# A third raw buffer for the down-projection's slabs, and the gates' DRAM table in the activation table's order

**Trace summary.** One profiled execution on the slowest core, in us unless ns is written; L12 is line 12 of the kernel. 1 busy time (PEld: TensorE's weight loads), 2 busy tenths in 40 slices (PEclk: granted clock), 3 DMA queues, 4 the chain that ended last, 5 costly groups with the idle time before them and its releaser, 6 DMA issues.

```text
span 3982.6 us, 60470 instructions
## 1 busy us (share of the span) xinstructions
PE 3900.5 (98%) x21569; PEld 3384.7 (85%) x21569; DVE 2836.7 (71%) x3790; ACT 1329.8 (33%) x1577; POOL 2275.2 (57%) x1162
## 2 busy tenths in 40 slices
PE   6999999999999999999999999999999999999998
PEld 5888888888887888888999999999987877788886
DVE  7555555566614459996777777777428999999999
ACT  3233332342213222234444444444322332333332
POOL 7344333444452345457888777786007777777772
PEclk9999999999999999999999999999999999999999
DMA  6555555543441236777888888875558999999995
GB/s 244 192 190 194 197 197 197 195 149 143 167 160 68 111 108 231 246 268 216 243 237 243 241 243 240 240 218 135 198 182 344 370 383 366 376 375 383 389 367 227
DMA packets 394063, 943.24 MB, mean 237 GB/s; under 512 B 104136, under 2 KB 202456, under 8 KB 327928
## 3 DMA queue, kind: packets, MB, share of 16 engines
q1 hardware_dynamic: 185816, 593.08, 41.4%
q0 software_dynamic: 88064, 176.47, 14.3%
q10 hardware_dynamic: 120096, 172.59, 12.5%
HBM read 846.85 MB, written 263.97 MB: 279 GB/s over the span
## 4 chain that ended last, share of the span: by engine, by line
PE 38%; issue 31%; POOL 14%; DVE 9%; DMA 4%; DVEq 2%; ACT 1%; POOLq 1%; ACTq 0%; SPq 0%
POOL wlo L761 13%; PE bank L1646 8%; PE bank L1647 8%; PE bank L1648 8%; PE bank L1703 3%; DVE wlo L1732 3%; PE bank L1704 3%; PE bank L1705 3%; DVE res L2358 3%; DMA raw<-in_weights 3%; DVE res L2377 1%; DVEq L2356 1%; PE bank L1365 1%; PE bank L1367 1%; PE bank L1366 1%
## 5 line engine op out<-in xcount | busy, mean ns | idle before, releaser
L761 POOL TENSOR_TENSOR wlo<-raw,whi 128x1024 fp32r<-128x1024 f32 x296 | 769.6, 2620 | 991.9 <-ACT whi L943 462.3
L823 POOL DMA_INDIRECT gates_d<-sel_g,place_u x384 | 752.6, 1960 | 198.2 <-DMA gates_d<-sel_g,place_u 104.6
L1365 PE MATMUL bank<-h_hi,whi 128*128 128x512 f32 x1712 | 675.1, 394 | 2.8 <-POOL wlo L761 1.6
L1367 PE MATMUL bank<-h_hi,wlo 128*128 128x512 f32 x1712 | 667.7, 390 | 0.0
L1366 PE MATMUL bank<-h_lo,whi 128*128 128x512 f32 x1712 | 667.2, 390 | 0.0
L1703 PE MATMUL bank<-whi,ew_hi 128*128 128x512 f32 x1408 | 552.3, 392 | 22.9 <-DVE wlo L1732 20.7
L1704 PE MATMUL bank<-wlo,ew_hi 128*128 128x512 f32 x1408 | 550.0, 391 | 0.0
L1705 PE MATMUL bank<-whi,ew_lo 128*128 128x512 f32 x1408 | 549.9, 391 | 0.0
L1646 PE MATMUL bank<-h_hi,p_hi 128*128 128x256 f32 x1600 | 453.8, 284 | 3.4 <-ACT h_lo L1272 3.2
L1648 PE MATMUL bank<-h_hi,p_lo 128*128 128x256 f32 x1600 | 453.6, 284 | 0.0
L1647 PE MATMUL bank<-h_lo,p_hi 128*128 128x256 f32 x1600 | 453.6, 283 | 0.0
(11 more groups left out here) (330 smaller groups left out, 7999.4 us busy)
## 6 DMA issues: line engine op xcount, KB each, us to landing
raw<-in_weights SPq DMA_DIRECT2D x338, 1024.0 KB, 5.4
v_rows_d<-in_weights ACTq DMA_DIRECT2D x96, 1024.0 KB
x_raw<-in_weights SPq DMA_DIRECT2D x50, 1024.0 KB, 5.3
parts_d<-in_weights SPq DMA_DIRECT2D x32, 1024.0 KB
v_rows_d<-in_weights SPq DMA_DIRECT2D x32, 1024.0 KB
gates_d<-zeros SPq DMA_DIRECT2D x32, 768.0 KB, 10.4
act_d<-mt ACTq DMA_DIRECT2D x128, 192.0 KB
act_in<-act_d SPq DMA_DIRECT2D x64, 384.0 KB, 8.6
```

The source lines that it names most:

```text
L761: pool.tensor_tensor(wlo[slot][:, part], raw[slot][:, part], whi[slot][:, part].bitcast(F32), ALU.subtract).then_inc(lo_made, 1)
L823: pool.indirect_dma_start(out=places_d, out_offset=bass.IndirectOffsetOnAxis(ap=place_u[:, t, k:k + 1], axis=0), in_=sel_g[:, t, k:k + 1], ...
L1365: pe.matmul(bank[:, :], whi[slot][:, cols], rhs_hi[:, c, :], start=c == 0, stop=False)
L1367: last = pe.matmul(bank[:, :], wlo[slot][:, cols], rhs_hi[:, c, :], start=False, stop=c == DC - 1)
```

**Starting point.**

- median time: 3986.04 us
- profiled execution: time / span: 3984.34 / 3982.6 us
- TensorE matmul busy: 3900.5 us (98%)
- VectorE busy: 2836.7 us (71%)
- ScalarE busy: 1329.8 us (33%)
- GpSimd busy: 2275.2 us (57%)
- slab loads into `raw`, whole kernel: 338 of 1024 KB, median 5.4 us to landing
- loads of gathered rows: 128, median 9.3 us to landing

**Task.**

```python
def peer_ffn(h, w_q, sub_keys, u_table, v_table):
    q = (h @ w_q).reshape(b, s, PEER_HEADS, 2, PEER_HALF)
    sc = jnp.einsum('bsrch,rckh->bsrck', q, sub_keys).astype(jnp.float32)
    ...
    top_sc, pos = lax.top_k(cand, PEER_TOPK)
    experts = jnp.take_along_axis(cand_idx, pos, axis=-1)
    gates = jax.nn.softmax(top_sc, axis=-1)
    ...
        u = u_table[ek]
        act = jax.nn.gelu(jnp.einsum('btd,btrkd->btrk', hk, u).astype(jnp.float32))
        w = (gk * act).astype(hk.dtype)
        return jnp.einsum('btrk,btrkd->btd', w, v_table[ek])
...
        h = layer_norm(alpha * h + ffn + ple, ln2_g[i], ln2_b[i])
```

**Modification.** A third raw buffer (`raw2`, in space beside the gathered parts) is used in turn for the down-projection's slabs, each buffer with its own semaphore; a slab's load waits for the low part of the slab three before it. The loops over the pairs on SyncE's and ScalarE's queues are written out. The gates' table is stored by partition first, as the activations' table is, so that two of its blocks lie in one run of 3 KB per partition; VectorE computes the scatter's addresses for that order with a few more operations.

```diff
+V_RAWS = 3
...
-    part_row = [w(f"part{i}", [P, PART_W], 32 + 2.5 * i) for i in range(ROWS)]
+    part_row = [w(f"part{i}", [P, PART_W], 30 + 2.5 * i) for i in range(ROWS)]
+    v_raw = raw + [w("raw2", [P, SL], 40)]
...
-    gates_d = dram("gates_d", [SB, 4, P, SD])
+    gates_d = dram("gates_d", [SB, P, 4, SD])
...
-                sp.dma_start(gate_in[q // 2][:, at, :], gates_d[bass.ds(sbn, 1), at].rearrange("a b p t -> p (a b) t")
+                sp.dma_start(gate_in[q // 2][:, at, :], gates_d[bass.ds(sbn, 1), :, at, :].rearrange("a p b t -> (a p) b t")
                              ).then_inc(aux_landed[q], 16)
...
-            def expert_slab(J, m):
-
-                c, k = V_SLABS[m]
-                sp.dma_start(raw[m % 2][:, :],
-                             weights[bass.ds(AT_V + 8 * J + 4 * k + c, 1), :, :].rearrange("a p n -> (a p) n")
-                             ).then_inc(raw_landed[m % 2], 16)
+            def expert_slab(n, landed):
+
+                c, k = V_SLABS[n % 8]
+                sp.dma_start(v_raw[n % V_RAWS][:, :],
+                             weights[bass.ds(AT_V + 8 * (n // 8) + 4 * k + c, 1), :, :].rearrange("a p n -> (a p) n")
+                             ).then_inc(landed, 16)

             def load_expert_slab(J, m):
-                sp.wait_ge(dve_lo_made, U_LATE + 8 * J + m - 1)
-                expert_slab(J, m)
+                n = 8 * J + m
+                if n >= V_RAWS:
+                    sp.wait_ge(dve_lo_made, U_LATE + n - V_RAWS + 1)
+                expert_slab(n, v_landed[n % V_RAWS])
...
-            with sp.Fori(0, PAIRS - 2) as J:
+            for J in range(PAIRS - 2):
                 expert_pair(J, True, True)
...
-            with act.Fori(0, PAIRS // 2 - 1) as j:
-                for z in range(2):
-                    expert_pair(2 * j + z, 1 - z, False)
-            expert_pair(PAIRS - 2, 1, False)
+            for J in range(PAIRS - 1):
+                expert_pair(J, (J + 1) % 2, False)
...
-            dve.scalar_tensor_tensor(place_f[:, :, :], sel_i[:, 0:TD, :], float(NK), sel_j[:, 0:TD, :], ALU.mult, ALU.add)
+            dve.tensor_copy(pos[:, 0:TD, :], sel_i[:, 0:TD, :])
+            dve.drain()
+            dve.tensor_scalar(pos_a[:, 0:TD, :], pos[:, 0:TD, :], 2, None, ALU.logical_shift_right)
+            dve.tensor_scalar(pos_b[:, 0:TD, :], pos[:, 0:TD, :], 3, None, ALU.bitwise_and)
+            dve.drain()
+            dve.tensor_copy(pos_af[:, 0:TD, :], pos_a[:, 0:TD, :])
+            dve.tensor_copy(pos_bf[:, 0:TD, :], pos_b[:, 0:TD, :])
+            dve.drain()
+            dve.scalar_tensor_tensor(place_f[:, :, :], sel_j[:, 0:TD, :], 4.0, pos_bf[:, 0:TD, :], ALU.mult, ALU.add)
+            dve.drain()
+            dve.scalar_tensor_tensor(place_f[:, :, :], pos_af[:, 0:TD, :], float(4 * P), place_f[:, :, :], ALU.mult,
+                                     ALU.add)
             dve.drain()
```

More of the change, by code:

```diff
@@ L404, in build_trunk @@
     dve_lo_made = sm("dve_lo_made")
+    v_landed = [sm(f"v_landed{i}") for i in range(V_RAWS)]
     x_raw_landed = [sm("x_raw_landed0"), sm("x_raw_landed1")]
@@ L576, in _ @@
                 for z in range(4):
-                    sp.dma_start(gates_d[bass.ds(4 * j + z, 1)].rearrange("a b p t -> p (a b) t"),
+                    sp.dma_start(gates_d[bass.ds(4 * j + z, 1)].rearrange("a p b t -> (a p) b t"),
                                  zeros[:, :].unsqueeze(1).to_broadcast([P, 4, SD])).then_inc(zeros_laid, 16)
@@ L654, in _ @@
             load_late(U_LATE)
-            def expert_slab(J, m):
-                c, k = V_SLABS[m]
-                sp.dma_start(raw[m % 2][:, :],
-                             weights[bass.ds(AT_V + 8 * J + 4 * k + c, 1), :, :].rearrange("a p n -> (a p) n")
-                             ).then_inc(raw_landed[m % 2], 16)
+            def expert_slab(n, landed):
[3 more added lines that the diff above has]
+                             ).then_inc(landed, 16)
             def load_expert_slab(J, m):
-                sp.wait_ge(dve_lo_made, U_LATE + 8 * J + m - 1)
-                expert_slab(J, m)
+                n = 8 * J + m
+                if n >= V_RAWS:
+                    sp.wait_ge(dve_lo_made, U_LATE + n - V_RAWS + 1)
+                expert_slab(n, v_landed[n % V_RAWS])
             sp.wait_ge(dve_lo_made, U_LATE)
-            expert_slab(0, 1)
+            expert_slab(1, raw_landed[1])
             AUX_AT = {3: 0, 6: 1, 7: 2, 9: 3}
@@ L814, in _ @@
             low_parts(2, (AT_U + U_PLAIN) // 2)
-            places_d = gates_d.rearrange("a b p t -> (a b p t)").unsqueeze(1)
+            places_d = gates_d.rearrange("a p b t -> (a p b t)").unsqueeze(1)
             pool.wait_ge(places_made, 1)
@@ L1326, in expert_pair @@
                 for m in range(7 if last else 8):
-                    slot = (m + 1) % 2
-                    act.wait_ge(raw_landed[slot], 16 * (RAW_V + 4 * J + (m + 1) // 2 + 1))
+                    n = 8 * J + m + 1
+                    slot, raw_n = n % 2, v_raw[n % V_RAWS]
+                    if n < 2:
+                        act.wait_ge(raw_landed[n], 16 * (RAW_V + 1))
+                    else:
+                        act.wait_ge(v_landed[n % V_RAWS], 16 * ((n - 2) // V_RAWS + 1))
                     act.wait_ge(v_done, V_AT[8] * J + V_AT[m] + 1)
@@ L1331, in expert_pair @@
                         part = slice(half * HALF, (half + 1) * HALF)
-                        act.activation(whi[slot][:, part], raw[slot][:, part], copy).then_inc(hi_made, 1)
+                        act.activation(whi[slot][:, part], raw_n[:, part], copy).then_inc(hi_made, 1)
                     if last:
@@ L2196, in weighted_lo, with low_part_of @@
                 tt(lo[:, at, :], ew[:, at, :], hi[:, at, :].bitcast(F32), ALU.subtract).then_inc(ew_made, 1)
-            def low_part_of(n, slot):
+            def low_part_of(n, slot, raw_at):
                 dve.wait_ge(hi_made, HI_LATE + 2 * n + 2)
-                tt(wlo[slot][:, :], raw[slot][:, :], whi[slot][:, :].bitcast(F32), ALU.subtract).then_inc(dve_lo_made, 1)
+                tt(wlo[slot][:, :], raw_at[:, :], whi[slot][:, :].bitcast(F32), ALU.subtract).then_inc(dve_lo_made, 1)
             def low_part(J, m):
-                low_part_of(U_LATE + 8 * J + m, m % 2)
+                n = 8 * J + m
+                low_part_of(U_LATE + n, n % 2, v_raw[n % V_RAWS])
             def first_weights(q):
@@ L2300, in fast_pair @@
                 else:
-                    low_part_of(0, 0)
+                    low_part_of(0, 0, raw[0])
                     dve.drain()
@@ L2330, in _ @@
             for n in range(1, 3):
-                low_part_of(n, n % 2)
+                low_part_of(n, n % 2, raw[n % 2])
             for p in range(8):
-                low_part_of(3 + p, (3 + p) % 2)
+                low_part_of(3 + p, (3 + p) % 2, raw[(3 + p) % 2])
                 if p % 2 == 1:
@@ L2336, in _ @@
             dve.drain()
-            low_part_of(U_LATE - 1, (U_LATE - 1) % 2)
+            low_part_of(U_LATE - 1, (U_LATE - 1) % 2, raw[(U_LATE - 1) % 2])
             low_part(0, 0)
```

**Estimate beforehand.** The prediction took TensorE to bound the down-projection, from 3000 us on. Its sum was 3986 - 12 (waits on slabs) - 2 (end of the kernel) + 1 (added operations and code) = 3973 us, range 3963 to 3984.

**After the run.** About level: a run takes 0.32% less time than it did.

The changed kernel takes 3970.82 us (median; 3967.29 to 3974.03) against 3982.6 us for the kernel before, timed beside it. The ratio is 0.9968 with a 95% interval of 0.9958 to 0.9978: faster by about 12 us (11.8 us between the medians, 12.7 us by the ratio).

A forecast was written before the change was run, and what follows sets the result against it.

The forecast's parts named there:

- The main cause: Down-projection: with three raw buffers a slab's load starts some 8 us of matmuls earlier, so TensorE's gaps mostly close.
- 12 us for the waits on slabs: Down-projection, from 3000 us on: 12 us of TensorE's 19.8 us of gaps return.
- The term for the end: End of the kernel: VectorE lags less, which saves 2 us.
- What does not return: Down-projection: not all 19.8 us returns; VectorE, busy 282 of 300 us, catches up slowly.
- The step that the gates' order lies off the path: Gates' load in longer runs shortens a wait off the path and eases the queues a little; no time counted.
- The landing of the gates: Gates' load in longer runs goes from 10.6 us towards the activations' 8.6 us.
- The small costs: New VectorE address operations and unrolled queue code add about 1 us or nothing to the path.
- The way to slower: Down-projection: extra slab in flight delays gathered rows, some 14 us beyond the saving, about 4000 us; chance of slower 0.07.

**Why the prediction was right, and in which steps it was not.**

**The main cause: the slab's load starts one slab earlier.** The prediction said that TensorE bounds the down-projection, that its gaps end with VectorE's low part of a slab, and that behind it stands the slab's load, which with two buffers can start only after the low part of the slab two before. That held, and VectorE's full list has a share in it (below). The chain that ended last, between 3000 and 3800 us, by line, first before and then after:

```profile
by line: DVE wlo L1732 14.6%; DVE res L2358 12.9%; DMA raw<-in_weights 12.9%; PE bank L1703 10.9%; PE bank L1704 10.6%; PE bank L1705 10.6%; DVEq L2356 5.6%; DVE res L2377 5.4%; ACT whi L1332 3.9%; DVEq L2375 3.4%; issue 3.2%; DVE res L1732
by line: PE bank L1710 24.4%; PE bank L1712 24.2%; PE bank L1711 24.2%; DVE wlo L1739 7.3%; DVE res L2377 6.5%; DVE res L2396 2.9%; ACT whi L1341 2.3%; DVEq L2394 1.9%; DVEq L2375 1.5%; issue 1.2%; DMA part<-parts_d,part_u 1.0%; DVE res L17
```

Before, the transfer of slabs is 12.9% of this chain and TensorE 32.1%; after, no slab's transfer is listed and TensorE has 72.8%. One such transfer on the chain before (start us, us, what), with the high and the low part that follow it:

```profile
3212.09 12.34 DMA raw<-in_weights
...
3225.49 1.05 ACT whi L1332
3226.57 2.29 DVE wlo L1732
```

With the third raw buffer alone, the gates' order left as it was, the kernel takes 0.9963 of the time before (0.9949 to 0.9976); the whole change takes 0.9968 (0.9958 to 0.9978). ScalarE's wait for raw slabs goes from 153.0 us to none in both, and TensorE's gaps between 3100 and 3800 us from 13.7 us to 6.3 and 6.5 us (each in a single execution; with two buffers and only the loops written out, a change whose time could not be told from the kernel before, they are 10.8 us). With the third buffer in place but the loads held back to the old moment, the gaps are 13.8 us again, in the longest execution of that kernel, and the ratio is 0.998 (0.9971 to 0.9989). So the earlier start is enough for the whole gain; without it some 8 us of gain stay, of which the gates' order by itself makes about 6.

**The size: 12 us for the waits on slabs, measured 13.2 us in the stage of one pair of executions.** The prediction took 12 of 19.8 us of gaps. With the third buffer alone the stage is 10.2 us shorter than before. With the loops alone written out it is 5.0 us shorter, though the timing shows no gain, so 13.2 us is not exact. The waits of TensorE fall by less, from 20.7 us and one more of 2.2 us to 15.0 us. A wait costs a little more than its line shows: around one of 1.48 us, two starts of matmuls are 1.87 us apart where 0.23 us is usual, and the next start is 0.10 us late too, together 1.74 us. Eight waits fewer make about 2 us by this. The granted clock early in the stage, from 2985 to 3049 us, was 0.97 before and 1.00 after, another 2 us in these two executions that the buffer need not have made; with the third buffer alone it was 0.97 too. That the whole sum, 13 us, came so near the 12 us between the medians is in part luck: it holds 2 us for the end of the kernel that did not come, and 12 us of gaps closed where 9.6 us did between 3000 and 3800 us (19.8 to 10.2 us).

**The term for the end, 2 us from less lag of VectorE, failed.** From the last group of products to the end it is 16.3 us before and 16.2 us after, and TensorE's waits after 3800 us are 3.1 and 4.8 us (4.8 us also with two buffers and the gates' new order). With VectorE doing half of each gathered row this end is 16.2 us as well, so less lag of VectorE does not shorten it.

**What does not return is VectorE's list, as the prediction had it.** It said that VectorE, busy 282 of 300 us, catches up slowly. With VectorE doing half of each gathered row and the bytes unchanged, the changed kernel takes 3954.55 us and between 3100 and 3800 us TensorE is busy 700.00 of 700 us, at a transfer share of 0.98. Five of the eleven waits that are left in the changed kernel lie in this stretch, about 121 us or two pairs apart, and five pairs, every second one, are followed by an extra row and an extra part on VectorE. One of these waits on the chain that ended last, in the changed kernel (start us, us, what):

```profile
3296.93 2.35 DVE res L2377
3299.28 0.26 DVEq L2394
3299.54 0.01 DVE picked L2387
3299.55 2.21 DVE wlo L1739
3301.77 0.12 issue
3301.89 0.49 PE bank L1710
```

No transfer stands in it: VectorE adds a row, picks a part, makes the low part, and TensorE goes on.

The other reading, that VectorE's lag alone had starved the two buffers, fell, but only in that form. With the same lighter VectorE, the kernel with two buffers takes 3973.19 us, 13.2 us less than before, and TensorE's waits for the low part fall from 20.7 to 10.2 us; yet ScalarE still waits 179.9 us for slabs. The third buffer alone saves 14.7 us, the lighter VectorE alone 13.2 us, the whole change with the lighter VectorE 31.8 us. TensorE's gaps come from both together: a slab that lands late, and a VectorE with too little idle time to make up for it.

**The step that the gates' order lies off the path failed for two buffers.** The prediction gave it no time of its own. Alone it makes the kernel before faster, 0.9985 (0.9976 to 0.9994), about 6 us; with the third buffer it adds nothing that can be measured (0.9968 with it, 0.9963 without). That the two do not add because both shorten the same wait, for a slab that lands late, is argued: with three buffers there is no such wait. What is shown is that the gates land sooner by it, 9.1 instead of 10.8 us in this stage with two buffers, and that the packets on the queue of the loads fall from 185,816 to 177,624 in the changed kernel, which is 128 for each of the 64 loads. That the slabs behind them land in time more often is argued: the waits of single executions with two buffers scatter too much (94.9 to 153.0 us) to show it. The new order also changes how the table's zeros are stored and its gates scattered in earlier stages, and no run parts that from the loads. The Trainium skill, in "DMA: Bandwidth & Descriptors", section "Queues, rings and completion order", has each DMA engine take turns between the queues that have work, a packet at a time. The trace agrees in what follows from it, a slab's landing that depends on what else is queued: the same 1 MB takes a median of 5.4 us over the whole kernel before and 8.0 us between 3100 and 3800 us, where the queue of the loads and that of the gathers fill 49.1% and 47.3% of the DMA engines' time; the turns themselves no run here shows.

**The landing of the gates, forecast as 8.6 us, was 6.5 us.** Most of that is not the order: with the buffer alone the gates land in 7.6 us in this stage, where they took 10.8 us. With three buffers the loads of activations and gates are issued just ahead of a slab's load, not behind one.

**The small costs, 1 us or nothing, held.** Written-out loops alone measure 0.9995 (0.9986 to 1.0004). VectorE's list for the tables ends later (1771.8 instead of 1765.2 us). The seven address operations make about 2.5 us of that; two unchanged operations behind them took 2.40 and 2.49 us in this execution instead of 0.22 and 0.28 us. Most of the delay goes into a wait that shrinks, VectorE's for ScalarE's high part of a sum, from 5.98 to 1.88 us; VectorE's first sum of the next stage starts at 1824.17 instead of 1823.46 us.

**The way to slower did not come.** It was that the extra slab in flight would delay the gathered rows. They land in 9.4 us instead of 9.3, and VectorE's waits for them fall from 2.5 to 0.6 us, although the slabs themselves land later, 9.4 instead of 8.0 us.

**What to carry to other kernels.**

When a bound engine's short gaps lead back to a load that an in-order engine has to release, ask when the load may start rather than how long it takes: one more buffer let the slabs land 1.4 us later and still removed every wait of ScalarE for them. Two cures need not add: the gates' order was worth about 6 us with two buffers and nothing measurable with three. So test each alone. And look at the busiest engine beside the bound one: with the waits for slabs gone, VectorE at 95% sets what is left.

**What was not expected of the hardware.**

Where TensorE has no gap left between 3100 and 3800 us, with the whole change and VectorE lightened, the times hardly spread: four lie between 3954.34 and 3955.26 us. The third buffer by itself does not show this: seven times before lie 6.9 us apart (3980.27 to 3987.18 us), seven of the changed kernel 6.7 us (3967.29 to 3974.03 us).

The transfers at a share of 0.98 (388 GB/s over 700 us) did not hold TensorE up at all once the slabs were asked for early enough and VectorE had less to do.

Halving VectorE's work on each gathered row made GpSimd's instructions that issue the gathers shorter as well, by the profile: between 3100 and 3800 us those for the parts took a mean of 1435 ns instead of 2071 ns, those for the rows 1551 instead of 1686 ns.
